# Attention values and softmax sums of two heads in separate PSUM banks, mask matmuls on off-diagonal blocks, and another order of the VectorE work in the recurrence

**Trace summary.** The page is one execution under the profiler, slowest core; times in us unless marked ns, Lnnn a source line. Parts: engine busy times, 40 slices in busy tenths (PEclk is TensorE's granted clock), DMA queues, the critical chain, the costliest instruction groups (busy, mean ns, idle before and its releaser), DMA issues.

```text
span 1387.1 us, 18855 instructions; the slowest of 8 cores (1375.1 to 1387.1 us)
## 1 busy us (share of the span) xinstructions
PE 1194.0 (86%) x6468; PEld 542.2 (39%) x6578; DVE 818.9 (59%) x1139; ACT 709.4 (51%) x856; POOL 217.4 (16%) x247
## 2 busy tenths in 40 slices
PE   3298878698999699999997887768999789999994
PEld 2143333243444244444443333323444334444443
DVE  2084777754444787782277567665444588776144
ACT  2327777553225666442353677755333666543253
POOL 1231011101100033331024001200000013333000
PEclk9599998899999799999998998979999989999997
DMA  9987427527985244632068432651446405553002
GB/s 205 155 111 121 62 38 134 97 52 97 128 125 89 49 82 82 109 67 42 1 106 115 82 55 63 128 106 24 80 86 111 90 0 110 105 103 63 0 9 113
DMA packets 63437, 117.82 MB, mean 85 GB/s; under 512 B 11184, under 2 KB 46448, under 8 KB 59504
## 3 DMA queue, kind: packets, MB, share of 16 engines
q0 software_dynamic: 46480, 95.10, 43.5%
q1 hardware_dynamic: 16864, 21.50, 5.5%
HBM read 196.01 MB, written 6.32 MB: 146 GB/s over the span
## 4 chain that ended last, share of the span: by engine, by line
PE 68%; DVE 10%; issue 8%; ACT 6%; DMA 6%; SPq 1%; DVEq 0%; ACTq 0%; POOL 0%; POOLq 0%
PE ps L141 67%; ACT sb_arena L147 5%; DVE sb_arena L150 3%; DVE sb_xT L150 3%; DMA sb_wsl<-wts 2%; DMA sb_wsl<-w_in_ext 2%; DMA sb_arena<-x 2%; ACT L147 1%; PE ps L144 1%; DVE sb_arena L162 1%; DVE sb_xT L156 1%; DVE sb_arena L153 1%; SPq L174 1%; ACT sb_confT L147 1%; DVE sb_arena L165 1%
## 5 line engine op out<-in xcount | busy, mean ns | idle before, releaser
L141 PE MATMUL ps<-sb_hT,sb_wsl 128*128 128x512 bf16 x2691 | 618.4, 387 | 47.6 <-DVE sb_modT L150 15.4
L141 PEld LDWEIGHTS ps<-sb_hT,sb_wsl 128*128 128x128 bf16 x2752 | 273.1, 100 | 387.4 <-issue 80.5
L156 DVE SCALAR_TENSOR_TENSOR sb_arena<-ps,sb_vecs,sb_arena 128x1020 f32<-128x1020 f32 x176 | 220.3, 1273 | 50.7 <-ACT sb_arena L147 50.6
L147 ACT ACTIVATE sb_arena<-ps,sb_vecs 128x1024 f32<-128x1024 f32 x98 | 116.9, 1195 | 148.0 <-PE ps L141 65.3
L147 ACT ACTIVATE sb_arena<-ps,sb_hbm 128x512 f32<-128x512 f32 x96 | 65.8, 688 | 159.8 <-PE ps L141 153.6
L156 DVE SCALAR_TENSOR_TENSOR sb_arena<-sb_arena,ps 128x512 f32<-128x512 f32 x96 | 65.4, 685 | 129.7 <-PE ps L141 129.5
L141 PE MATMUL ps<-sb_arena 128*128 128x512 bf16 (+5 forms) x591 | 118.5, 340 | 26.2 <-ACT sb_arena L147 18.2
L147 ACT ACTIVATE sb_arena<-sb_xT 128x512 bf16<-128x512 f32 x128 | 73.0, 621 | 130.0 <-DVE sb_xT L156 123.5
L147 ACT ACTIVATE sb_arena<-ps 128x512 f32<-128x512 f32 (+4 forms) x140 | 88.0, 647 | 77.6 <-PE ps L141 68.4
L156 DVE SCALAR_TENSOR_TENSOR sb_xT<-ps,sb_der,sb_xT 128x512 f32<-128x512 f32 x64 | 47.6, 749 | 122.4 <-PE ps L141 116.6
L174 POOL DMA_DIRECT2D sb_wsl<-wts x71 | 39.5, 557 | 477.4 <-PE ps L141 448.3
(11 more groups left out here) (110 smaller groups left out, 1231.7 us busy)
## 6 DMA issues: line engine op xcount, KB each, us to landing
sb_wsl<-wts POOLq DMA_DIRECT2D x30, 1024.0 KB, 9.3
sb_wsl<-w_mod POOLq DMA_DIRECT2D x24, 1024.0 KB, 13.9
sb_wsl<-wts POOLq DMA_DIRECT2D x16, 768.0 KB, 10.5
sb_upad<-sb_confT SPq DMA_DIRECT2D x128, 71.3 KB, 3.8
sb_wsl<-wts POOLq DMA_DIRECT2D x16, 384.0 KB, 6.6
sb_arena<-wts POOLq DMA_DIRECT2D x8, 704.0 KB, 12.6
sb_wsl<-wts POOLq DMA_DIRECT2D x8, 704.0 KB, 6.6
sb_arena<-x SPq DMA_DIRECT2D x8, 512.0 KB, 19.3
```

Of the source, the lines that this page charges most:

```text
L141: return Ins(self.e and self.e.matmul(out, lhsT, rhs, start=start, stop=stop))
L147: return Ins(self.e and self.e.activation(out=out, in_=in_, func=func, **kw))
L156: return Ins(self.e and self.e.scalar_tensor_tensor(out=out, in0=in0, scalar=scalar, in1=in1, op0=op0, op1=op1))
```

**Starting point.**

| what | value |
|---|---|
| time before, median | 1389.81 us |
| the profiled execution: its time; span of its slowest core (core 6) | 1388.72 us; 1387.1 us |
| spans of all cores | 1375.1 to 1387.1 us |
| TensorE matmul busy | 1194.0 us (86%) |
| TensorE weight load busy | 542.2 us (39%) |
| VectorE busy | 818.9 us (59%) |
| ScalarE busy | 709.4 us (51%) |
| chain that ended last, by engine | PE 68%, DVE 10%, issue 8%, ACT 6%, DMA 6% |

**Task.**

```python
DEPTH, D_MODEL, HEAD_DIM, ATTN_BLOCK, WINDOW = 2, 1024, 64, 128, 128   # 8 query heads, 2 key heads
def _layer(x, mod, lp, ctx):
    sh1, sc1, g1, sh2, sc2, g2 = jnp.split(mod, N_MOD, axis=-1)
    y, cache = _mixers(x * (1 + sc1) + sh1, lp, ctx)
    x = _layer_norm(ALPHA * x + g1 * y, lp['ln1_g'], lp['ln1_b'])
    f = _conv_ffn(x * (1 + sc2) + sh2, lp)
    x = _layer_norm(ALPHA * x + g2 * f, lp['ln2_g'], lp['ln2_b'])
...
def _attend(q, k_ctx, v_ctx, sink, k_lat=None, v_lat=None):   # latent tokens, per block of 128 queries
    s_ctx = einsum(qj, kc)
    s_band = where(mj, einsum(qj, kj), NEG_INF)               # mj: |i - j| <= 128
    p = softmax(concatenate([s_ctx, s_band, sink_logit]))
    return einsum(p[..., :n_ctx], vc) + einsum(p[..., n_ctx:n_ctx + 3 * ATTN_BLOCK], vj)
...
def _bi_rglru(x, lp, h0):                                     # for each direction d of two
    r, i = sigmoid(x @ lru_wa[d] + lru_ba[d]), sigmoid(x @ lru_wx[d] + lru_bx[d])
    log_a = -LRU_C * softplus(-lru_lambda[d]) * r
    a = exp(log_a)
    b = sqrt(-expm1(2 * log_a)) * (i * x)
    h = _linear_scan(a, b, h0[:, d], reverse=(d == 1))        # outputs of both directions are added
...
def _conformer_conv(x, lp):
    a, g = jnp.split(x, 2, axis=-1)
    u = _dwconv(a * sigmoid(g), conf_dw_w, conf_dw_b, CONF_CONV // 2)   # 31 taps
    return silu(_layer_norm(u, lp['conf_ln_g'], lp['conf_ln_b']))
```

**Change tried.** The values of both heads now go into the two column halves of one bank, and their sums into the two halves of another: four matmuls of 64 columns a tile in place of two of 128. VectorE evicts over all 128 partitions: a copy of the value bank, then the sum bank plus the sink. The matmuls that add the mask leave out the diagonal block of a tile, whose mask is zero, and the mask table holds only the other blocks. In the recurrence VectorE reads the packed convolution of c - 1 right after the gated input of c; the products that feed the scans (now dve_drive) of both directions come ahead of both scans; and in the last chunk the modulation's small operations (dve_mod_b) come ahead of the scans. The hunks left out declare the index of a unit's last tile (unit_last) and build the shorter mask table.

```diff
@@ -52,12 +52,17 @@
     return out
 
 
+def side_blocks(kb, jl, jh):
+
+    return [j for j in (kb - 1, kb + 1) if jl <= j <= jh]
+
+
 MASK_OFF = {}
 _m = 0
 for _th in range(2):
     for (_kb, _jl, _jh) in band_tiles(_th):
         MASK_OFF[(_th, _kb)] = _m
-        _m += 128 * (_jh - _jl + 1)
+        _m += 128 * len(side_blocks(_kb, _jl, _jh))
 MASK_COLS = _m
 
 
@@ -265,7 +270,7 @@
     maskb = sb("maskb", [128, MASK_COLS], BF16)
     lruw = sb("lruw", [128, 16, 128], BF16)
     lrudg = sb("lrudg", [128, 16, 128], BF16)
-    esink = sb("esink", [128, DEPTH, 8], F32)
+    esink = sb("esink", [128, DEPTH, 4], F32)
     fin = sb("fin", [128, 32], F32)
     fint = sb("fint", [32, 128], F32)
     fcwf = sb("fcwf", [128, DEPTH, 2, 2, NFF], F32)
@@ -593,8 +599,15 @@
             for e_ in range(2):
                 pe.matmul(ps[:, e_, 0:n], kT[own[e_], ver[e_], kb * 128:(kb + 1) * 128], qT[own[e_], c, jl * 128:(jh + 1) * 128],
                           start=True, stop=False)
+            blocks = side_blocks(kb, jl, jh)
+            first = (blocks[0] - jl) * 128
             for e_ in range(2):
-                ins = pe.matmul(ps[:, e_, 0:n], identb[:], maskb[:, mo:mo + n], start=False, stop=True)
+                if len(blocks) == 2:
+                    out = ps[:, e_, 0:384].rearrange("p (b t) -> p b t", b=3)[:, ::2, :]
+                    add = maskb[:, mo:mo + 256].rearrange("p (b t) -> p b t", b=2)
+                else:
+                    out, add = ps[:, e_, first:first + 128], maskb[:, mo:mo + 128]
+                ins = pe.matmul(out, identb[:], add, start=False, stop=True)
         ins.then_inc(grp, ("S", l, gi))
 
     def pe_values(pe, l, gi):
@@ -608,13 +621,16 @@
             pe.wait_ge(vaug_ok, (l, 1))
             q0, q1 = jl * 128 - th * 512, (jh + 1) * 128 - th * 512
         pe.wait_ge(by_act, ("S", l, gi))
-        for e_ in range(2):
-            group = ("O", l, c, th, e_)
+        for i in range(2):
+            group = ("O", l, c, th, i)
             if ti == 0:
-                pe_bank(pe, group, 4 + (2 * (c * 2 + th) + e_) % 3)
-            vv = cvaug[:, g * 2 + e_, kb, :] if kind == "ctx" else vaug[:, g * 2 + e_, kb, :]
-            ins = pe.matmul(PG(group)[:, q0:q1], vv, pt[gi % NPT][:, e_, 0:q1 - q0], start=(ti == 0), stop=(ti == ntl - 1))
-            ins.then_inc(pv_done, (l, gi, e_))
+                pe_bank(pe, group, 4 + (2 * (c * 2 + th) + i) % 3)
+            for e_ in range(2):
+                lane = slice(64 * (e_ ^ i), 64 * (e_ ^ i) + 64)
+                vv = cvaug[:, g * 2 + e_, kb, lane] if kind == "ctx" else vaug[:, g * 2 + e_, kb, lane]
+                ins = pe.matmul(PG(group)[64 * e_:64 * e_ + 64, q0:q1], vv, pt[gi % NPT][:, e_, 0:q1 - q0],
+                                start=(ti == 0), stop=(ti == ntl - 1))
+            ins.then_inc(pv_done, (l, gi, i))
 
     def pe_attn(pe, l):
         for gi in range(NT + LAG):
@@ -937,7 +953,9 @@
     def act_prepare(act):
         for l in range(DEPTH):
             act.activation(derl[:, l, 8:16], V(l, "llam", 0, 8), AF.Exp, scale=-1.0).then_inc(pre_act, (l, "exp"))
-            act.activation(esink[:, l, :], V(l, "sink", 0, 8), AF.Exp).then_inc(pre_act, (l, "sink"))
+            for e_ in range(2):
+                own = slice(64 * e_, 64 * e_ + 64)
+                act.activation(esink[own, l, :], V(l, "sink", e_, 7)[own, ::2], AF.Exp).then_inc(pre_act, (l, "sink", e_))
         for l in range(DEPTH):
             act.wait_ge(pre_dve, (l, "plus"))
             act.activation(derl[:, l, 0:8], derl[:, l, 8:16], AF.Ln).then_inc(pre_act, (l, "log"))
@@ -1205,6 +1223,24 @@
             dve.tensor_tensor(qT[:, int(name[1]), tsl(th)], t1, sh, ALU.add).then_inc(rot_ok, (l, name, th))
         dve.wait_ge(rot_ok, (l, name, th))
 
+    def dve_sums(dve, l, c, th):
+        gi = unit_last[(c, th)]
+        dve.wait_ge(pre_act, (l, "sink", 1))
+        if (c, th) != (0, 0):
+            dve.wait_ge(attn_ok, (l, c if th else c - 1, 1 - th))
+        dve.wait_ge(pv_done, (l, gi, 0))
+        dve.tensor_copy(ob, PG(("O", l, c, th, 0))).then_inc(by_dve, ("O", l, c, th, 0))
+        dve.wait_ge(pv_done, (l, gi, 1))
+        dve.tensor_scalar(rd, PG(("O", l, c, th, 1)), esink[:, l, c:c + 1], ALU.add).then_inc(by_dve, ("O", l, c, th, 1))
+
+    def dve_inverse(dve, l, c, th):
+        dve.wait_ge(by_dve, ("O", l, c, th, 1))
+        dve.reciprocal(rd, rd).then_inc(rd_ok, (l, c, th))
+
+    def dve_divide(dve, l, c, th):
+        dve.wait_ge(rd_ok, (l, c, th))
+        dve.tensor_tensor(attnT[:, c, tsl(th)], ob, rd, ALU.mult).then_inc(attn_ok, (l, c, th))
+
     def dve_attn(dve, l):
         dve.wait_ge(ld["ropec"], 0)
         dve.wait_ge(ld["ropes"], 0)
@@ -1215,26 +1251,11 @@
         dve.wait_ge(by_act, ("win", l, "xb3", 1))
         dve.tensor_scalar(xbpad[:, :, 1:4, 0:2], xbpad[:, :, 0:3, SEG:SEG + 2], flag[:, 0:1], ALU.mult)
         dve.tensor_scalar(xbpad[:, :, 0:3, SEG + 2:SEG + 3], xbpad[:, :, 1:4, 2:3], flag[:, 0:1], ALU.mult).then_inc(xbh_ok, l)
-        gi = -1
         for c in range(4):
             for th in range(2):
-                gi += 4 + len(band_tiles(th))
-                dve.wait_ge(pre_act, (l, "sink"))
-                if (c, th) != (0, 0):
-                    dve.wait_ge(attn_ok, (l, c if th else c - 1, 1 - th))
-                for e_ in range(2):
-                    group = ("O", l, c, th, e_)
-                    own = slice(e_ * 64, e_ * 64 + 64)
-                    oth = slice(64 - e_ * 64, 128 - e_ * 64)
-                    ps = PG(group)
-                    dve.wait_ge(pv_done, (l, gi, e_))
-                    dve.tensor_scalar(rd[own, :], ps[oth, :], esink[own, l, 2 * c + e_:2 * c + e_ + 1], ALU.add).then_inc(rd_ok, (l, c, th, e_))
-                    dve.tensor_copy(ob[own, :], ps[own, :]).then_inc(by_dve, group)
-                dve.wait_ge(rd_ok, (l, c, th, 1))
-                dve.reciprocal(rd, rd).then_inc(rd_ok, (l, c, th, 2))
-                dve.wait_ge(rd_ok, (l, c, th, 2))
-                dve.wait_ge(by_dve, ("O", l, c, th, 1))
-                dve.tensor_tensor(attnT[:, c, tsl(th)], ob, rd, ALU.mult).then_inc(attn_ok, (l, c, th))
+                dve_sums(dve, l, c, th)
+                dve_inverse(dve, l, c, th)
+                dve_divide(dve, l, c, th)
 
     def dve_xlb(dve, l, c):
         dve.wait_ge(by_act, ("lc", l, c))
@@ -1258,13 +1279,16 @@
         dve.tensor_tensor(u[:, 1:4, 0:15], *by_flag(u[:, 0:3, SEG:SEG + 15]), ALU.mult)
         dve.tensor_tensor(u[:, 0:3, SEG + 15:SEG + 30], *by_flag(u[:, 1:4, 15:30]), ALU.mult).then_inc(uh_ok, (l, c))
 
-    def dve_scan(dve, l, c, d):
+    def dve_drive(dve, l, c, d):
         a, i_ = Ab[d], Ib[c % 2][d]
         dve.wait_ge(root_ok, (l, c, d))
         dve.wait_ge(ix_ok, (l, c, d))
         dve.tensor_tensor(i_, Sb[d], i_, ALU.mult).then_inc(b_ok, (l, c, d))
         edge = segs(a)[:, 1:4, 0:1] if d == 0 else segs(a)[:, 0:3, SEG - 1:SEG]
         dve.tensor_tensor(edge, *by_flag(edge), ALU.mult).then_inc(edge_ok, (l, c, d))
+
+    def dve_scan(dve, l, c, d):
+        a, i_ = Ab[d], Ib[c % 2][d]
         dve.wait_ge(b_ok, (l, c, d))
         dve.wait_ge(edge_ok, (l, c, d))
         init = h0t[:, l * 8 + d * 4 + c:l * 8 + d * 4 + c + 1]
@@ -1291,13 +1315,16 @@
             if c < 3:
                 dve_xlb(dve, l, c + 1)
             dve_glu(dve, l, c)
-            dve_scan(dve, l, c, 0)
             if c > 0:
                 dve_conv_out(dve, l, c - 1)
+            dve_drive(dve, l, c, 0)
+            dve_drive(dve, l, c, 1)
+            if c == 3:
+                dve_mod_b(dve, l)
+            dve_scan(dve, l, c, 0)
             dve_scan(dve, l, c, 1)
             dve_final(dve, l, c)
             dve.tensor_tensor(lruT[:, c, :], Ib[c % 2][0], Ib[c % 2][1], ALU.add).then_inc(lru_ok, (l, c))
-        dve_mod_b(dve, l)
 
     def dve_conv_out(dve, l, c):
         dve.wait_ge(grp, ("cc", l, c))
```

More of the change, by code:

```diff
@@ L495, in build_program @@
     NT = len(att_tiles)
+    unit_last = {t_[:2]: gi for gi, t_ in enumerate(att_tiles)}
     LAG = 5
@@ L1669, in _mask_table @@
             off = MASK_OFF[(th, kb)]
-            for j in range(jl, jh + 1):
+            for i, j in enumerate(side_blocks(kb, jl, jh)):
                 q = np.arange(128)[None, :]
@@ L1675, in _mask_table @@
                     ok = np.broadcast_to(np.array(kb // 2 == j // 2), (128, 128))
-                m[:, off + (j - jl) * 128: off + (j - jl + 1) * 128] = np.where(ok, 0.0, NEGM)
+                m[:, off + i * 128: off + (i + 1) * 128] = np.where(ok, 0.0, NEGM)
     return m
```

**Effect.** Faster: a run takes 0.7% less time than it did.

The changed kernel took 1376.6 us in the median of 6 runs (1374.44 to 1381.13), the kernel before 1388.95 us in the median of its 6; the ratio is 0.993, with a 95% interval from 0.9918 to 0.9942. Two executions of the kernel before here, and many on the chip of the first four experiments, those of the kernel before included, had cores that ran slower at a lower granted clock, so ratios leave out the slowest executions, and those four experiments are read from the stages of their traces.

A forecast was written before the change was run, and what follows sets the result against it. Attention was taken as bound by TensorE and ScalarE in turn, with TensorE stopping 5.11 us in two chunks a layer of the recurrence; 6 + 4.5 + 11 - 2 + 2, about 21 us, gave 1368 us, range 1352 to 1382.

The forecast's parts named there:

- The freed bank in attention: Attention: copying first at eviction removes TensorE's 0.44 us stall on an output bank in 16 units, about 6 us.
- should cost little: Attention: twice as many value matmuls cost little, since the packed convolution runs four column groups at 57 ns a matmul.
- the halves overlap: Attention's value matmuls: 64-column groups overlap; if not, 3.5 us more in each of 16 units, about 1420 us.
- The shorter masks: Attention's mask matmuls: no diagonal block, about 0.5 us a unit, 4 to 5 us of 8 counted.
- the sum: Whole kernel: 6 + 4.5 + 11 - 2 + 2, about 21 us less.
- The convolution read ahead of the scans: Recurrence: read about 5 us earlier, first drive delayed 1.3 us; 2.5 to 3 us a chunk, about 11 in four.
- I expect 2.5 to 3 us to be left per chunk: Recurrence: gain from the earlier convolution read after the first drive's delay, about 11 us in four chunks.
- The modulation ahead of the last scans: Recurrence: the modulation's small operations, now ahead of the last scans, give back about 1 us a layer.
- The start: Start of the kernel: the shorter mask load may give 2 us.

The follow-up runs named there:

- the first four experiments: Kernel before with VectorE's order alone (ratio 1.013), shorter masks alone (0.986, unclear), column halves and new eviction alone (1.0162); changed kernel with unread matmuls added (0.976).

**Why the prediction was wrong.**

The direction was right, and the size was not: the kernel was to take 1368 us, about 21 us less, and took 1376.6, ratio 0.993; the mean span of the profiled executions fell by 9.1 us. Those 9.1 us are attention with each layer's first chunk (4.3, from the shorter masks in the main), the new order in the other chunks of the recurrence (2.2), the shorter mask load at the start (2.0), and 0.6 elsewhere. **The main cause that it was not more: the new order replaced TensorE's wait of 5.11 us for VectorE by one of 3.58 us for ScalarE, so that each such wait gave back 1.1 to 1.5 us and not 2.5 to 3, and late transfers took part of that. The second cause: in attention the change from full-width to half-width matmuls ate what the freed bank gave.** Behind the new wait TensorE ran at its lower clock, as it had behind the old one, so the change gained next to nothing there. How much that holds back was shown by putting matmuls that nobody reads into the new wait: with nothing else changed the kernel took 1365 to 1368 us. With three quarters of the packed convolution's input transfers left out as well, so that it reads old rows, the stretch from the first to the fourth chunk took 56.4 us in each layer, where it was 62.7 and 63.4 before and still 61.7 and 62.2 after the change.

- **The freed bank in attention, 6 us forecast: wrong.** TensorE's stall for the copy that frees an output bank did go. It had been smaller than forecast: 0.44 us was read on a core whose trace lacks a matmul record, and on the six cores with all records it cost about 0.35 us by estimate (two value matmuls 0.57 us apart, 0.22 in a run), in 14 of the 16 units of two heads and 512 queries, so 5 us. The step that failed is that the doubled value matmuls "should cost little". That the halves overlap was right: 256 of them took 42.0 us, 164 ns each. But each band tile goes from full-width mask matmuls to half-width value matmuls, and there the weight loads no longer run ahead under the masks; with the halves alone put into the kernel before, the values of a three-block tile came 0.43 us after the masks' start in place of 0.34. Five such tiles a unit cost a little more than the stall had, and attention's period for two units rose from 19.07 to 19.22 us. The Trainium skill, TensorEngine Tiling (Array Packing), section Key Properties, says that changing the tiling mode drains TensorE. The traces fit that, with 0.09 to 0.10 us a change; whether the drain or the load that isn't pulled ahead makes up that time no run here separates.
- **The shorter masks, 4.5 us forecast: right.** Put into the kernel before alone, they shortened the period to 18.4 us, 0.32 us a unit or 5 us in 16, wherever TensorE kept its clock. With the halves the period is 18.48 us, so the two together gave 0.3 us a unit, 4.7 us in 16, and not the 10.5 of the sum; the stages show 4.3.
- **The halves' unforeseen good side.** With the masks alone TensorE dropped to its lower clock in 34 of 80 overlapping pairs of units (19.8 to 20.0 us a pair). In the change, with masks and halves together, it did so in none, and in 6 of 240 in the three kernels made from the change (with added matmuls, with fewer transfers, with both). In the kernel before it had done so in 8 of 80, on two cores (20.5 us). Each count is of one execution, and why the halves help is not shown.
- **The convolution read ahead of the scans, 2.5 to 3 us a chunk: the path was right, and its length was not.** The 5.11 us wait for VectorE went. The read delayed the first drive and ScalarE's table load, as forecast. The step that failed is "I expect 2.5 to 3 us to be left per chunk": it leaves a wait of 2.1 to 2.6 us, and 3.58 us were measured, on some cores with another 0.42 us ahead of the local convolution. Read, drive, table load and the first gate's activation stand in series, 5.66 us from the start of the read to the last gate, and the drive took 1.83 us beside a GpSimd product, not 1.22. Four waits at 1.1 to 1.5 us are by estimate 4 to 6 us, where 11 were forecast.
- **The clock, which the sum doesn't name.** After the change the eight local convolution matmuls behind that wait took 3.2 us, and 1.9 with TensorE kept busy by added matmuls. This is no new cost: before the change four gate matmuls behind the longer wait took 1.86 us (four in a row took 1.02 a chunk earlier), and the local convolution 2.59: by estimate 1.5 us lost there, against 1.3 after. But it is what was left to gain. The step from the first chunk to the second is 20.0 to 21.6 us after the change and 19.2 us with TensorE kept busy, on all cores; it was 22.2 before. The Trainium skill, TensorE: Matmul & The Clock Gate, Part 1, says that an idle TensorE runs at 1.2 GHz and a busy one at 2.4. The trace agrees: behind the wait of 3.58 us the weight loads follow each other every 0.43 us, and later every 0.21.
- **A missing term: the transfers.** A chunk's 16 transfers into the convolution's only input buffer are issued when the convolution of the chunk before has ended. Before the change a chunk was long enough for them. After it, TensorE waited 0.4 to 2.6 us for them on five of eight cores, and on two of these a step took 24.5 and 24.7 us. Without three quarters of them that wait is gone, and the stretch from the first to the fourth chunk is 2 us shorter in the second layer, 0.1 us in the first.
- **The modulation ahead of the last scans, 2 us lost: not told apart.** The last step grew by 0.6 us in each layer, but was 1.2 us shorter than before with TensorE kept busy, so the lower clock is in that too. TensorE's wait for the modulation's bank fell from 7.70 to 1.43 us, but ScalarE goes on to the merge's first gates only when the last chunk is done, so that TensorE then waits for it, 7.27 us. Together that is 1.0 us more a layer, the size that was forecast. The lines before (core 6) and after (core 7), first layer:

```profile
277.73 5.96 PE L141 MATMUL ps<-sb_hT,sb_wsl 128*128 128x512 bf16 x16 [7.70 <-DVE sb_modT L150]
```

```profile
266.53 1.89 PE L146 MATMUL ps<-sb_hT,sb_wsl 128*128 128x512 bf16 x8 [1.43 <-DVE sb_modT L155]
...
275.69 3.57 PE L146 MATMUL ps<-sb_hT,sb_wsl 128*128 128x512 bf16 x8 [7.27 <-ACT sb_arena L152]
```

- **The start, 2 us: right.** 105.9 to 103.9 us in the means; on one chip, 104.2 and 104.3 us with the long mask table against 102.3 and 102.1 with the short one.

Worked out from the stages: of 21.5 us forecast, attention was short by 6, the recurrence by 7. The order alone, put into the kernel before, shortened the chunks by 2.8 us in both layers together, on the four cores that kept their clock, so it didn't need the rest of the change to fall short.

**What to carry to other kernels.**

When a wait of TensorE is taken away, look for the next one on the same path, and price the matmuls behind it at the clock that they will have after it: here a 3.6 us wait cost another 1.3 us, about as much as the longer wait before it had cost (by estimate 1.5 us), so taking 1.5 us off the wait left that price standing. A change that packs matmuls into part of the array is priced with its neighbours: each change between full-width and half-width matmuls had a price that the sum of the matmuls' columns doesn't show. And an order that shortens a loop shortens the time for everything that runs beside it: the transfers of the next round had slack only as long as the loop was slow.

**What the runs showed of the hardware.**

- A change from full-width masks to half-width values cost 0.09 to 0.10 us, and the loads of the half-width weights did not run ahead under the full-width matmuls (they waited 0.21 us behind masks of two blocks and 0.32 us behind masks of three, and began with the first value matmul).
- With less work in the mask matmuls TensorE's clock was lower, not higher: with shorter masks and full-width values, four value matmuls took 1.37 to 1.49 us instead of 0.81 in part of the tiles, and the granted clock over 62 us of attention in the slowest core was 0.94, against 0.98 before and 0.99 after the change.
- A VectorE product of two tiles took 1.83 us instead of 1.22 when a GpSimd product was running: GpSimd began at 222.67 us and ended at 224.57, VectorE began at 223.83 and so lost 0.6 us. In the kernel before the same GpSimd product, 224.94 to 227.86 us, held a product of 3 elements until 227.88: 1.87 us instead of 0.16. The Trainium skill, SBUF — State Buffer, section Who interferes with whom, says that a VectorE instruction with two inputs in SBUF contends with a GpSimd instruction that reads SBUF. These traces agree. What it costs the chunk was not tried by itself.
